# A state-space loop of nine windows made into eight, with the K product behind it and the sine step moved within the window

**Trace summary.** One profiled execution on the slowest core, in us unless ns is written; L12 is line 12 of the kernel. 1 busy time (PEld: TensorE's weight loads), 2 busy tenths in 40 slices (PEclk: granted clock), 3 DMA queues, 4 the chain that ended last, 5 costly groups with the idle time before them and its releaser, 6 DMA issues.

```text
span 3990.9 us, 35652 instructions
## 1 busy us (share of the span) xinstructions
PE 2447.9 (61%) x11418; PEld 2021.6 (51%) x11418; DVE 2199.8 (55%) x2700; ACT 1252.7 (31%) x1773; POOL 2657.1 (67%) x1192
## 2 busy tenths in 40 slices
PE   6899977998410110100000008999999999889997
PEld 5788755777300100100000006888888888768775
DVE  7788222131799999999999984222232222221322
ACT  4666544444200000000000003444434444333553
POOL 5200333876587877878788886777787777666555
PEclk9999987998755555555555558999999999988998
DMA  5444422664699999999999995555555555444444
GB/s 162 131 125 131 134 84 70 183 190 150 251 420 381 418 405 383 417 407 422 378 422 422 405 399 162 164 171 162 164 173 165 170 163 167 134 159 137 132 127 142
DMA packets 238655, 935.94 MB, mean 235 GB/s; under 512 B 37664, under 2 KB 39840, under 8 KB 171680
## 3 DMA queue, kind: packets, MB, share of 16 engines
q0 software_dynamic: 73728, 536.90, 32.7%
q1 hardware_dynamic: 156576, 390.13, 32.2%
q10 hardware_dynamic: 8192, 6.90, 0.6%
HBM read 927.02 MB, written 2.10 MB: 233 GB/s over the span
## 4 chain that ended last, share of the span: by engine, by line
PE 55%; DVE 21%; issue 8%; POOL 7%; ACT 3%; DMA 3%; DVEq 2%; ACTq 1%; POOLq 0%
PE products L599 39%; PE products L1131 8%; DVE arena L2416 8%; DVE arena L2404 7%; POOL arena L2136 7%; DMA arena<-peer_up_in,arena 2%; DVE arena L946 1%; PE products L620 1%; PE products L888 1%; PE products L1905 1%; PE products L1880 1%; DMA arena<-peer_down_in,arena 1%; ACT weights_high L531 1%; PE products L911 1%; ACTq L1820 1%
## 5 line engine op out<-in xcount | busy, mean ns | idle before, releaser
L543 POOL TENSOR_TENSOR weights_low<-arena,weights_high 128x1024 fp32r<-128x1024 f32 x528 | 1287.1, 2445 | 625.3 <-ACT weights_high L531 624.2
L599 PE MATMUL products<-weights_high,input_high 128*128 128x512 f32 x2432 | 991.7, 408 | 555.4 <-DVE weights_low L543 533.1
L531 ACT ACTIVATE weights_high<-arena 128x1024 fp32r<-128x1024 f32 x612 | 645.7, 1059 | 1126.2 <-PE products L599 963.8
L599 PE MATMUL products<-weights_high,input_low 128*128 128x512 f32 x2432 | 963.3, 396 | 0.0
L599 PE MATMUL products<-weights_low,input_high 128*128 128x512 f32 x2432 | 963.0, 396 | 0.0
L599 PEld LDWEIGHTS products<-weights_high,input_high 128*128 128x128 f32 x2432 | 468.3, 193 | 654.8 <-DVE weights_low L543 326.3
L2416 DVE SCALAR_TENSOR_TENSOR arena<-arena 128x2048 f32<-128x2048 f32 x256 | 611.6, 2389 | 29.4 <-DMA arena<-peer_up_in,arena 4.4
L2136 POOL DMA_INDIRECT arena<-peer_down_in,arena x256 | 507.6, 1983 | 174.3 <-DVE arena L2404 88.1
L2136 POOL DMA_INDIRECT arena<-peer_up_in,arena x256 | 552.1, 2157 | 82.6 <-issue 80.0
L2404 DVE SCALAR_TENSOR_TENSOR arena<-arena 128x2048 f32<-128x2048 f32 x256 | 573.7, 2290 | 22.5 <-DMA arena<-peer_down_in,arena 20.1
L620 PE MATMUL products<-arena 128*128 128x128 f32 x248 | 58.0, 409 | 852.8 <-DVE arena L2436 720.2
(11 more groups left out here) (311 smaller groups left out, 2913.4 us busy)
## 6 DMA issues: line engine op xcount, KB each, us to landing
arena<-dsa_in SPq DMA_DIRECT2D x320, 512.0 KB, 3.5
arena<-w_in_in SPq DMA_DIRECT2D x128, 512.0 KB, 3.8
arena<-mla_wide_in SPq DMA_DIRECT2D x97, 512.0 KB, 3.5
arena<-w_attn_o_in SPq DMA_DIRECT2D x32, 512.0 KB, 3.6
arena<-w_out_in SPq DMA_DIRECT2D x32, 512.0 KB, 4.1
arena<-peer_w_query_in SPq DMA_DIRECT2D x32, 512.0 KB, 4.4
arena<-dsa_w_out_in SPq DMA_DIRECT2D x32, 512.0 KB, 3.6
arena<-glu_w_b_in SPq DMA_DIRECT2D x16, 512.0 KB, 3.7
```

Source lines behind the costliest of these rows:

```text
L531: nc.scalar.activation(w_hi[:, u % RING, :, at], ring[:, u % RING, :, at], ACT.Copy).then_inc(hi_made, 1)
L543: ops.tensor_tensor(w_lo[:, u % RING, :, at], ring[:, u % RING, :, at], w_hi[:, u % RING, :, at].bitcast(F32), op=ALU.subtract).then_inc(l ...
L599: mm = nc.tensor.matmul(PS[:, bank(b) + t, 0:width], x[:, x0 + n, at], y, start=n == 0 and m == 0, stop=n == len(parts) * PK - 1 and m == 2)
```

**Timings so far.**

| what | value |
|---|---|
| time, median of 3 | 3992.67 us (3982.44 to 3992.88) |
| the profiled execution: time, span | 3992.67 us, 3990.9 us |
| mean granted TensorE clock | 0.804 |
| busy, TensorE / VectorE / ScalarE / GpSimd | 61% / 55% / 31% / 67% |

**Reference program.**

```python
h = rms_norm(x, mix_norm_g[l])
proj = h @ w_in[l]
q, k, v, u, gate_a, gate_b = jnp.split(proj, IN_SPLITS, axis=-1)
...
y_ssm = (y_fwd + y_bwd).reshape(b_, s_, SSM_WIDTH) + ssm_d[l] * ug.reshape(b_, s_, SSM_WIDTH)
y_act = jax.nn.gelu(y_ssm, approximate=False)
...
def s5_direction(u, a_re, a_im, log_step, b_re, b_im, c_re, c_im, reverse):
    lam = lax.complex(a_re.astype(jnp.float32), a_im.astype(jnp.float32))
    step = jnp.exp(log_step.astype(jnp.float32))[:, None]
    lam_bar = jnp.exp(lam * step)
    b_mat = lax.complex(b_re.astype(jnp.float32), b_im.astype(jnp.float32))
    b_bar = ((lam_bar - 1.0) / lam)[:, :, None] * b_mat
    bu = jnp.einsum('bsgc,gnc->bsgn', u.astype(jnp.complex64), b_bar)
    a = jnp.broadcast_to(lam_bar[None, None], (1, s_, SSM_GROUPS, SSM_STATE))
    _, states = lax.associative_scan(_ssm_combine, (a, bu), reverse=reverse, axis=1)
    c_mat = lax.complex(c_re.astype(jnp.float32), c_im.astype(jnp.float32))
    return jnp.real(jnp.einsum('bsgn,gcn->bsgc', states, c_mat))
```

**Patch.** The loop over slots ends one window earlier (64 slots instead of 72 behind the second U product), and chunk 0 is prepared beside the second U product, chunk k worked on beside gate k. The K product follows on its own, in front of V, and GpSimd makes the low halves of its last four parts. Within a window, VectorE's last steps of the angles move from m = 2 to m = 6; ScalarE's sine, cosine and their finish move from m = 3 and m = 6 to m = 7; VectorE's product that gives the sine of the doubled angle moves from m = 6 to m = 0 of the next window. The sum y is taken at m = 7 instead of m = 0 of the next window, its GELU at m = 0, ahead of the second spread of C, instead of m = 1. The transposes of the second half of U stay at slots 1 and 2, which now belong to chunk 0.

```diff
--- before.py
+++ after.py
@@ -115,7 +115,7 @@
 B_CQ = B_DO + 4
 
 B_TURNS = 4
-X_IN, X_U, X_B = 0, (8, 10), tuple(12 + B_TURNS * k for k in range(SSM_KT))
+X_IN, X_U, X_B = 0, (8, 14), (10,) + tuple(16 + B_TURNS * k for k in range(SSM_KT - 1))
 X_K = 16 + B_TURNS * (SSM_KT - 1)
 X_Q, X_MER, X_H2, X_PQ = X_K + 2, X_K + 10, X_K + 18, X_K + 26
 X_DSA_IN = X_PQ + 3 * 4
@@ -1555,11 +1555,11 @@
 
         TURNS_HI, TURNS_LO, TURNS, DECAY = range(PARS)
         SSM_TURN_BANK, BU_BANK, TAP_BANK, Y_BANK = 4, 5, 6, 7
-        SSM_SLOTS = PARTS * (SSM_KT + 1)
+        SSM_SLOTS = PARTS * SSM_KT
 
         def ssm_step(n):
 
-            return n // PARTS - 1, n % PARTS
+            return n // PARTS, n % PARTS
 
         def ssm_part(n):
 
@@ -1604,7 +1604,7 @@
         def ssm_pool(pool, n):
 
             k, m = ssm_step(n)
-            if m == 4 and -1 <= k < SSM_KT - 1:
+            if m == 4 and k + 1 < SSM_KT:
                 wait_from(pool, scanned, k + 1)
                 for d in range(2):
                     some = slice(1, CHUNKS) if d == 0 else slice(0, CHUNKS - 1)
@@ -1704,9 +1704,12 @@
         def ssm_dve(dve, n):
 
             k, m = ssm_step(n)
-            more = -1 <= k < SSM_KT - 1
-            if m == 0 and k >= 1:
-                take_y(dve, k - 1)
+            more = k + 1 < SSM_KT
+            if m == 0 and k >= 0:
+                dve.wait_ge(trig_ready, k + 1)
+                nc.vector.scalar_tensor_tensor(out=sin_t.rearrange("p d n -> p (d n)"), in0=turn_t[:, 0].rearrange(
+                    "p u j -> p (u j)"), scalar=2.0, in1=turn_t[:, 2].rearrange("p u j -> p (u j)"),
+                    op0=ALU.mult, op1=ALU.mult)
             if m == 1 and more:
                 dve.drain()
                 for dst, coef in ((0, TURNS_HI), (1, TURNS), (2, TURNS_LO)):
@@ -1717,12 +1720,6 @@
                 dve.drain()
                 nc.vector.tensor_scalar(turn_t[:, 1], turn_t[:, 1], MAGIC, None, ALU.add)
             if m == 2:
-                if more:
-                    dve.drain()
-                    nc.vector.scalar_tensor_tensor(out=turn_t[:, 1], in0=turn_t[:, 1], scalar=MAGIC, in1=turn_t[:, 0],
-                                                   op0=ALU.subtract, op1=ALU.subtract)
-                    dve.drain()
-                    nc.vector.tensor_tensor(turn_t[:, 3], turn_t[:, 2], turn_t[:, 1], op=ALU.subtract).then_inc(angles, 1)
                 if k >= 0:
                     rotate(dve, k, 0)
                 if more:
@@ -1749,25 +1746,24 @@
             if m == 6 and more:
                 if k < 0:
                     dve.wait_ge(b_spread, 2)
+                nc.vector.scalar_tensor_tensor(out=turn_t[:, 1], in0=turn_t[:, 1], scalar=MAGIC, in1=turn_t[:, 0],
+                                               op0=ALU.subtract, op1=ALU.subtract)
+                dve.drain()
+                nc.vector.tensor_tensor(turn_t[:, 3], turn_t[:, 2], turn_t[:, 1], op=ALU.subtract).then_inc(angles, 1)
                 scale_c(dve, k + 1, 0)
-                dve.wait_ge(trig_ready, k + 2)
-                nc.vector.scalar_tensor_tensor(out=sin_t.rearrange("p d n -> p (d n)"), in0=turn_t[:, 0].rearrange(
-                    "p u j -> p (u j)"), scalar=2.0, in1=turn_t[:, 2].rearrange("p u j -> p (u j)"),
-                    op0=ALU.mult, op1=ALU.mult)
-            if m == 7 and more:
-                scale_c(dve, k + 1, 1)
-
-        def take_y(dve, k):
-
-            dve.wait_ge(y_made, k + 1)
-            dve.wait_ge(skip_ready, k + 1)
-            wait_from(dve, y_act, k)
-            nc.vector.tensor_tensor(y_sum, PS[:, Y_BANK, 0:4 * CHUNKS], skip_u, op=ALU.add).then_inc(y_read, 1)
+            if m == 7:
+                if k >= 0:
+                    dve.wait_ge(y_made, k + 1)
+                    dve.wait_ge(skip_ready, k + 1)
+                    wait_from(dve, y_act, k)
+                    nc.vector.tensor_tensor(y_sum, PS[:, Y_BANK, 0:4 * CHUNKS], skip_u, op=ALU.add).then_inc(y_read, 1)
+                if more:
+                    scale_c(dve, k + 1, 1)
 
         def ssm_b_turn(n):
 
             k, m = ssm_step(n)
-            return (k + 1, m - 4) if m >= 4 and -1 <= k < SSM_KT - 1 else None
+            return (k + 1, m - 4) if m >= 4 and k + 1 < SSM_KT else None
 
         def ssm_u_turn(n):
 
@@ -1780,18 +1776,18 @@
                 h = n // PARTS + 1
                 made(act, W_U + h)
                 nc.scalar.activation(rows[:, h], PS[:, bank(h):bank(h) + 2], ACT.Copy).then_inc(evac[h], 2)
+            if m == 0 and k >= 1:
+                finish_y(act, k - 1)
             if m in (7, 0):
                 kk = k + 1 if m == 7 else k
                 if 0 <= kk < SSM_KT:
                     spread_c(act, kk, int(m == 0))
-            if m in (3, 4) and -1 <= k < SSM_KT - 1:
+            if m in (3, 4) and k + 1 < SSM_KT:
                 spread_b(act, k + 1, m - 3)
             if m == 1 and k >= 1:
-                finish_y(act, k - 1)
-            if m == 1 and k >= 0:
-                made(act, W_G + k)
-                nc.scalar.activation(G[:, :, k * NC:(k + 1) * NC], PS[:, bank(k):bank(k) + 2], ACT.Sigmoid)\
-                    .then_inc(evac[k % 2], 2)
+                made(act, W_G + k - 1)
+                nc.scalar.activation(G[:, :, (k - 1) * NC:k * NC], PS[:, bank(k - 1):bank(k - 1) + 2], ACT.Sigmoid)\
+                    .then_inc(evac[k % 2 ^ 1], 2)
             if m == 2 and k >= 0:
                 act.wait_ge(taps_made, 2 * k + 2)
                 wait_from(act, taps_in, 16 * 2 * CHUNK * k)
@@ -1824,19 +1820,17 @@
                 act.wait_ge(turn_ready, after(X_B[kk] + j))
                 nc.scalar.activation(BT[:, j // 2, 4 * (j % 2):4 * (j % 2) + 4].rearrange("p u n -> p (u n)"),
                                      PS[:, SSM_TURN_BANK], ACT.Copy).then_inc(turned, 1)
-            if m == 3 and -1 <= k < SSM_KT - 1:
+            if m == 7 and k + 1 < SSM_KT:
                 act.wait_ge(angles, k + 2)
+                wait_from(act, state_ready, k + 1)
                 nc.scalar.activation(turn_t[:, 0], turn_t[:, 3], ACT.Sin, scale=float(np.pi))
                 nc.scalar.activation(turn_t[:, 1], turn_t[:, 3], ACT.Abs)
                 act.drain()
                 nc.scalar.activation(turn_t[:, 2], turn_t[:, 1], ACT.Sin, scale=-float(np.pi), bias=half_pi)
                 nc.scalar.activation(turn_t[:, 3], turn_t[:, 0], ACT.Square, scale=float(np.sqrt(2.0)))
-            if m == 6 and -1 <= k < SSM_KT - 1:
-                wait_from(act, state_ready, k + 1)
                 act.drain()
                 nc.scalar.activation(cos_t.rearrange("p d n -> p (d n)"), turn_t[:, 3].rearrange("p u j -> p (u j)"),
                                      ACT.Copy, scale=-1.0, bias=1.0).then_inc(trig_ready, 1)
-
         def finish_y(act, k):
 
             act.wait_ge(y_read, k + 1)
@@ -2051,17 +2045,16 @@
 
             for k in range(2):
                 load_matrices(sp, k)
-            for n in range(SSM_SLOTS + PARTS):
+            for n in range(SSM_SLOTS + 2 * PARTS):
                 w, m = divmod(n, PARTS)
                 col = 4096 + w * NC if w < SSM_KT else 2048 + (w - SSM_KT) * NC
                 fill(sp, W_G + w, 0, parts_of(w_in, col), [m])
-                if m == 2 and w >= 2:
-                    load_taps(sp, w - 2)
-                if m == 4 and 2 <= w < SSM_KT:
-                    load_matrices(sp, w)
-                if m == 3 and w >= 4 and w % 2 == 0:
-                    spread_y(sp, w - 3)
-            spread_y(sp, SSM_KT - 1)
+                if m == 2 and 1 <= w <= SSM_KT:
+                    load_taps(sp, w - 1)
+                if m == 4 and 1 <= w < SSM_KT - 1:
+                    load_matrices(sp, w + 1)
+                if m == 3 and w >= 3 and w % 2:
+                    spread_y(sp, w - 2)
             with sp.Fori(0, QUADS) as i:
                 fill(sp, W_Q, i, parts_of(w_in, i * NC))
             with sp.Fori(0, 4) as i:
@@ -2108,14 +2101,14 @@
             split_lo(pool, nc.gpsimd, W_U + 1, 0, range(RING))
             pool.wait_ge(zeroed, 1)
             for n in range(-PARTS, SSM_SLOTS):
-                if n < PARTS:
+                if n < 0:
                     split_lo(pool, nc.gpsimd, *ssm_part_of(n + RING))
-                if n == 4:
+                if n == 4 - PARTS:
                     pool.wait_ge(par_ready, 2)
                 ssm_pool(pool, n)
-            pool.wait_ge(lo_made, PARTS * W_V + RING)
-            split_lo(pool, nc.gpsimd, W_V, 0, range(RING, PARTS))
-            rounds(W_Q, 4 * 4 + 2)
+            pool.wait_ge(lo_made, PARTS * W_K + RING)
+            split_lo(pool, nc.gpsimd, W_K, 0, range(RING, PARTS))
+            rounds(W_V, 1 + 4 * 4 + 2)
             pool.wait_ge(h2_ready, 1)
             with pool.Fori(0, NT * PEER_H // 2) as j:
                 pool.wait_ge(experts_ready, j + 1)
@@ -2164,10 +2157,15 @@
             split_hi(act, W_U, 0, range(RING, PARTS))
```

(15 more changed lines are left out.)

**Estimate beforehand.** The prediction took TensorE to bound the kernel in the chunks. Start and tail at +3.5 us and border waits at +26 us gave 4022 us, then 4016 as part replaces small waits; range 3984 to 4038 us.

**Outcome.** Change in run time: +1.2%.

The changed kernel takes 4034.78 us (median; 4032.58 to 4041.99), the kernel before 3992.66 us. The ratio is 1.0115, with a 95% interval of 1.0095 to 1.0136. The medians lie 42 us apart, and the ratio of 1.0115 stands for 46 us: 1.1% slower.

The account below looks back on a forecast made before the run.

Parts of the forecast that it names:

- TensorE sets the time in the chunks: Through the chunks TensorE was said to set the time, 97% busy at full clock, with no TensorE work removed.
- ScalarE needs about 11 us from part 7 to the second spread, TensorE 7.4 us, so a wait of 3.7 us: At each chunk border TensorE reaches the tap products after 7.4 us and waits 3.7 us for ScalarE's 11 us of work.
- Seven such waits are 26 us, of which 6 only replace small waits: Inside the loop, waits at seven chunk borders add 26 us; replacing small waits of today lowers the total from 4022 to 4016.
- The start and the tail come to +3.5 us: Before and behind the loop: chunk 0's earlier start, its added copies and the K product alone, together +3.5 us.
- an earlier start of chunk 0: At the start, chunk 0 is prepared one product earlier and starts at 103 us instead of 130: -27 us.
- a dearer chunk 0: In chunk 0, the second set of copies falls in and the first sine and cosine come just before: +9 us.
- the K product on its own: Behind the loop, which loses one window, the K product runs alone: +21.5 us.
- the waits at the borders would only take the place of others: Follow-up rival: border waits replace other waits; the cost is the 21.5 us K product; within 10 us of 4035; no chance given.
- the early stalls would vanish: Rival: spreads keep up at the borders and 20 us of early stalls disappear, giving 3975 us; faster had chance 0.15.

**Why the forecast had the right side and half the size.**

**The main cause.** The changed kernel is slower because, at each of seven chunk borders, TensorE waits about 4 us for ScalarE and then works at the lower of its clock levels for a few microseconds. The seven borders cost 34.7 of the 44.6 us by which the changed kernel starts its transposes of K later. Moving the sine and cosine to the last slot of a window, and the GELU of y ahead of the second spread of C, puts 11.7 us of ScalarE's work between the end of a weight product and the end of the spread that the tap products need, while TensorE gets there after 7.5 us. With the sine and cosine alone put back, the kernel took 4001.9 us instead of 4034.8. With all these places put into the old loop of nine windows and nothing else changed, the old kernel rose from 3989.7 to 4025.3 us.

**"TensorE sets the time in the chunks": right.** Each chunk held 36.97 us of TensorE work in 38.28 us before, so a microsecond of waiting there had almost no slack to go into.

**"ScalarE needs about 11 us from part 7 to the second spread, TensorE 7.4 us, so a wait of 3.7 us": right.** The trace has 11.7 and 7.5 us, a wait of 2.87 us at the first border and of 4.2 to 4.5 at the others, 28.2 us over seven. The forecast summed the instructions in ScalarE's order, and that order was kept without a gap. It left out one copy of B's transposes of 0.60 us, which is the difference.

The Trainium skill, "ScalarE: Activation LUTs", section "What ACT_TABLE_LOAD costs", gives 1283 ns for the load and about 1380 ns of drain, 2.66 us for every switch. The load agrees (1.28 us). The drain does not show here: the load began at 290.63 us and the GELU behind it at 291.92 us, 1.29 us later. The measurement decides. An estimate with the page's 2.66 us for each of the two switches would have made the chain 2.8 us too long.

**"Seven such waits are 26 us, of which 6 only replace small waits": the step that failed.** The term priced the border as waiting alone, 20 us net, and the seven borders cost 34.7 us. The waiting grew by 20.4 us, from 7.8 to 28.2, so that part was right. The other 14.3 us, 2.0 us a border, are matmuls that got slower, and the forecast had nothing for them. TensorE was busy 249.17 instead of 234.87 us with the same 1433 matmuls. It is the clock: after a wait of 4.19 us, 16 tap products took 3.62 us instead of 1.94 and the next matmuls of 512 columns started 0.43 us apart instead of 0.23, at a granted clock of 0.50. Full speed is 2.4 GHz, and the slow stretch is its other level, 1.2 GHz. The trace of the kernel before showed this already: its matmuls were at the lower level behind a wait of 8.59 us at the start.

The Trainium skill, "TensorE: Matmul & The Clock Gate", section "Wait — 56ns, not 53.3ns?", gives 426.7 ns from start to start of 512 columns at 1.2 GHz and 215.7 ns at 2.4 GHz. The trace agrees at the lower level (0.43 us) and has 0.227 us at the higher, in products of this kind; the measurement decides.

The clock's part is not a fixed price of a border. With only the GELU put back behind the spread, the seven waits fell from 28.2 to 16.1 us, 2.44 to 2.47 us at most borders, and the clock stayed at its full level behind five of them. The slower matmuls fell from 14.3 to 4.6 us, and the kernel took 4014.8 us. Nor does the length of the wait decide it alone: ahead of chunk 0 a wait of 2.39 us was followed by the lower level, and the gap of 1.04 us ahead of the last y products was followed by it in two of the seven kernels measured and not in the other five. What else decides it stays open.

**"The start and the tail come to +3.5 us": right in kind, too small.** They are the loop's shift by one product: an earlier start of chunk 0 (-27 us said), a dearer chunk 0 (+9) and the K product on its own (+21.5). The eight windows alone, with every step back in its old place, cost 9.3 us (3999.0 against 3989.7), and the trace of the changed kernel has 9.9 us for the three. The first spread of B ran at 88.7 us, where 90 was said, and the slots of chunk 0 began at 102.5 us, where 103 was said. But in the kernel before they began at 127.1 us and not at 130. A wait of 2.4 us for the move of the second U product, which now comes right ahead of chunk 0's first B products, was left out as well, so these products came 21.5 us earlier. Chunk 0 cost 7.7 us more (9 was said). The K product on its own moved the first transposes of K by 23.7 us, of which 1.7 are a wait for GpSimd's low halves. The earlier start does not quite pay for the product that is no longer hidden.

**The rivals.** That the waits at the borders would only take the place of others was refuted by the kernel with nine windows and the moved steps, 35.7 us slower than the kernel before. That the early stalls would vanish was wrong as well: the first spread of B still makes TensorE wait 14.4 us, against 8.6 us before, and the second set of small copies makes it wait 6.5 us, now in chunk 0. With these copies issued one in a slot, TensorE reached chunk 1 8.3 us earlier.

**What to carry to other kernels.**

When steps move within a software pipeline, add up the in-order work of the helper engine between the event that frees it and the result that the bottleneck needs next, and set it against the bottleneck's own time to that point. The excess is paid at every turn of the loop, though the helper is far from busy on average: ScalarE was busy 25.6 of 43.9 us in a chunk of the slower kernel. Then price the wait with what comes behind it: here a wait of about 4 us cost about 2 us more in matmuls at the lower clock (1.3 to 2.7 in the two chunks shown), and waits of mostly 2.4 us cost 0.7 us on average. Then look for the waits that a step put back brings elsewhere: putting the GELU back took 12.1 us from the tap products' waits and brought 6.6 us of new ones before the y products of the same stretch.

**What the runs showed of the hardware.**

A short gap in TensorE's work can cost half as much again in clock: 28.2 us of waits brought 14.3 us of slower matmuls. At the chunk borders gaps of 4.2 us were followed by the lower level each time, gaps of 2.4 to 2.7 us at two of six borders.

The length of the gap alone does not tell. Gaps of 2.87 and 2.89 us at the first border were followed by 16 tap products in 3.57 and 3.62 us instead of 1.93. One of 2.39 us ahead of chunk 0 was followed by a granted clock of 0.50, and so was one of 1.04 us in two kernels, with 10 us at 0.50, while five other kernels kept the full clock behind the same gap.

A table load of 1.28 us was all that a change of function cost on ScalarE here: the next instruction began 1.29 us after the load did.

Sixteen small copies issued by ScalarE in a row hold its instruction stream for 10.4 to 11.5 us, 0.65 to 0.72 us each, and what TensorE needs from ScalarE stands behind them. Issued one in a slot they no longer made TensorE wait.
